# Expert rows of V split between TensorE and VectorE by columns in place of by rows

### What is the reference?

```python
def peer(xn, w_pq, sub_keys1, sub_keys2, expert_u, expert_v):
    ...
    def one(args):
        x_c, e_c, g_c = args
        u = expert_u[e_c]
        a = jnp.einsum('td,thkd->thk', x_c, u).astype(jnp.float32)
        w = (g_c * jax.nn.gelu(a, approximate=False)).astype(x_c.dtype)
        return jnp.einsum('thk,thkd->td', w, expert_v[e_c])
    ...

def reference(...):
    ...
        h = h + peer(rms_norm(h, g_ffn[l]), w_pq[l], sub_keys1[l], sub_keys2[l], expert_u[l], expert_v[l])
    return rms_norm(h, g_final)
```

### What does the change do?

Every one of a head's 16 V rows is now split by columns. TensorE multiplies columns 0 to 1023 of all 16 rows (two banks in place of four), VectorE adds columns 1024 to 2047. The eight diagonal matrices in memory become a ring of eight for 16 uses, so that ScalarE waits for TensorE before it writes numbers 8 to 15. A slot is free for the next head's U row when both engines have used it. The squares and the residual of the final norm follow the halves.

```diff
@@ -39,7 +39,7 @@
 CROSS_HEADS = 4
 CB = KB // CROSS_HEADS
 ROUTER_HEADS, TOPK, NKEYS = 8, 16, 128
-ON_PE = TOPK // 2
+DIAGS = TOPK // 2
 NCH = 512
 UB = 2
 RING = 4
@@ -278,7 +278,7 @@
         gate_sum = [sb(f"gate_sum{n}", [P, 1]) for n in range(2)]
         gate_inv = [sb(f"gate_inv{n}", [P, 1]) for n in range(2)]
         counts = sb("counts", [P, TOPK])
-        diag = arena[:, EXTRA_AT:EXTRA_AT + ON_PE * P].rearrange("p (k n) -> p k n", k=ON_PE)
+        diag = arena[:, EXTRA_AT:EXTRA_AT + DIAGS * P].rearrange("p (k n) -> p k n", k=DIAGS)
 
         bank = [ctx.enter_context(nc.psum_tensor(f"bank{n}", [P, NCH], F32)) for n in range(8)]
 
@@ -501,8 +501,8 @@
                         if v:
                             hold(pool, dotted, head * TOPK + k + 1, passed)
                         elif not isinstance(head, int) or head:
-                            semaphore, at = (combined, k) if k < ON_PE else (added, k - ON_PE)
-                            hold(pool, semaphore, (head - 1) * ON_PE + at + 1, passed)
+                            pool.wait_ge(combined, (head - 1) * TOPK + k + 1)
+                            hold(pool, added, (head - 1) * TOPK + k + 1, passed)
                         elif k < EARLY:
                             hold(pool, weights_used, L_pq.u0 + PER_CHUNK + LEAD + 1 + LEAD * k, passed)
                         elif k in first_waits:
@@ -772,9 +772,11 @@
 
                 act.wait_ge(weighted, head + 1)
                 if not isinstance(head, int) or head:
-                    act.wait_ge(combined, head * ON_PE)
-                for k in range(ON_PE):
-                    act.activation(diag[:, k, :], ident[:, :], ACT.Copy,
+                    act.wait_ge(combined, head * TOPK)
+                for k in range(TOPK):
+                    if k >= DIAGS:
+                        act.wait_ge(combined, head * TOPK + k - DIAGS + 1)
+                    act.activation(diag[:, k % DIAGS, :], ident[:, :], ACT.Copy,
                                    scale=weight[:, k:k + 1]).then_inc(diagonal, 1)
 
             gates(0, 0)
@@ -795,8 +797,11 @@
 
             def out_squares(t):
 
-                for c in range(CHUNKS):
-                    act.wait_ge(residual, 3 + CHUNKS * t + c)
+                for n, c in enumerate((2, 3, 0, 1)):
+                    if n == 0:
+                        act.wait_ge(added, heads // T * (t + 1) * TOPK)
+                    elif c < 2:
+                        act.wait_ge(residual, 3 + CHUNKS // 2 * t + c)
                     ins = act.activation(scr[:, t, c * NCH:(c + 1) * NCH], h[:, t, c * NCH:(c + 1) * NCH], ACT.Square,
                                          accum_out=out_ssq[:, CHUNKS * t + c:CHUNKS * t + c + 1])
                 ins.then_inc(squares, 1)
@@ -1128,7 +1133,7 @@
                 r.wait()
 
                 if not isinstance(head, int) or head >= 2:
-                    dve.wait_ge(combined, (head - 1) * ON_PE)
+                    dve.wait_ge(combined, (head - 1) * TOPK)
                 r.mark(dve.tensor_scalar(neg_best[parity][:, :], best[:, 0:1], -1.0, None, ALU.mult))
                 r.link(dve.scalar_tensor_tensor(out=expert_id[parity][:, :], in0=chosen[:, 0, :], scalar=float(NKEYS),
                                                 in1=chosen[:, 1, :], op0=ALU.mult, op1=ALU.add))
@@ -1155,6 +1160,11 @@
             for kind, j in AFTER_PQ:
                 step(kind, j)
 
+            def half(of, t):
+                if isinstance(t, int):
+                    return of[:, t, D // 2:D]
+                return of.rearrange("p t n -> p (t n)")[:, bass.ds(t * D + D // 2, D // 2)]
+
             def token(of, t):
                 return of[:, t, :] if isinstance(t, int) else of.rearrange("p t n -> p (t n)")[:, bass.ds(t * D, D)]
 
@@ -1170,7 +1180,7 @@
                 dve.wait_ge(gates_ready, head + 1)
                 r.link(dve.reciprocal(gate_inv[parity][:, :], gate_sum[parity][:, :]))
                 if not isinstance(head, int) or head:
-                    dve.wait_ge(diagonal, head * ON_PE)
+                    dve.wait_ge(diagonal, head * TOPK)
                 dve.wait_ge(activated, head + 1)
                 dve.scalar_tensor_tensor(out=weight, in0=act_out, scalar=gate_inv[parity][:, 0:1],
                                          in1=gate[parity][:, :], op0=ALU.mult, op1=ALU.mult).then_inc(weighted, 1)
@@ -1178,21 +1188,19 @@
             def adds(head, t):
 
                 dve.wait_ge(weighted, head + 1)
-                for k in range(ON_PE, TOPK):
+                cols = half(h, t)
+                for k in range(TOPK):
                     dve.wait_ge(rows_landed[k], 32 * head + 32)
-                    if not isinstance(head, int) or head or k > ON_PE:
-                        dve.wait_ge(added, head * ON_PE + k - ON_PE)
-                    dve.scalar_tensor_tensor(out=token(h, t), in0=expert_rows[:, SLOTS[k], :], scalar=weight[:, k:k + 1],
-                                             in1=token(h, t), op0=ALU.mult, op1=ALU.add).then_inc(added, 1)
+                    if not isinstance(head, int) or head or k:
+                        dve.wait_ge(added, head * TOPK + k)
+                    dve.scalar_tensor_tensor(out=cols, in0=expert_rows[:, SLOTS[k], D // 2:D], scalar=weight[:, k:k + 1],
+                                             in1=cols, op0=ALU.mult, op1=ALU.add).then_inc(added, 1)
 
             def finish(t):
 
-                dve.wait_ge(added, heads // T * (t + 1) * ON_PE)
-                for c in range(CHUNKS):
-                    if c == CHUNKS - 1:
-                        dve.wait_ge(combined, heads // T * (t + 1) * ON_PE)
-                    else:
-                        dve.wait_ge(summed, (CHUNKS - 1) * t + c + 1)
+                dve.wait_ge(added, heads // T * (t + 1) * TOPK)
+                for c in range(CHUNKS // 2):
+                    dve.wait_ge(summed, CHUNKS // 2 * t + c + 1)
                     at = slice(c * NCH, (c + 1) * NCH)
                     dve.tensor_tensor(h[:, t, at], h[:, t, at], bank[CHUNKS * t + c][:, :], ALU.add).then_inc(residual, 1)
                 dve.wait_ge(squares, NORMS.index(N_OUT + t) + 1)
@@ -1438,16 +1446,20 @@
 
             def combine(head, t, first=False, last=False):
 
-                for k in range(ON_PE):
+                for k in range(TOPK):
                     pe.wait_ge(rows_landed[k], 32 * head + 32)
-                    pe.wait_ge(diagonal, head * ON_PE + k + 1)
-                    for c in range(CHUNKS):
-                        ins = pe.matmul(bank[CHUNKS * t + c][:, :], diag[:, k, :],
+                    pe.wait_ge(diagonal, head * TOPK + k + 1)
+                    for c in range(CHUNKS // 2):
+                        ins = pe.matmul(bank[CHUNKS * t + c][:, :], diag[:, k % DIAGS, :],
                                         expert_rows[:, SLOTS[k], c * NCH:(c + 1) * NCH],
-                                        start=(first and k == 0), stop=(last and k == ON_PE - 1))
-                        if last and k == ON_PE - 1 and c < CHUNKS - 1:
+                                        start=(first and k == 0), stop=(last and k == TOPK - 1))
+                        if last and k == TOPK - 1:
                             ins.then_inc(summed, 1)
-                    ins.then_inc(combined, 1)
+                    if last and k == TOPK - 1:
+                        pe.wait_ge(summed, CHUNKS // 2 * (t + 1))
+                        pe.sem_inc(combined, 1)
+                    else:
+                        ins.then_inc(combined, 1)
 
             chunks_out(pe, L_pq.c0 + CHUNKS)
             groups_out(pe, n_groups)
```

### What does the profiler show before the change?

One profiled execution on the slowest core, in us unless ns is written; L12 is line 12 of the kernel. 1 busy time (PEld: TensorE's weight loads), 2 busy tenths in 40 slices (PEclk: granted clock), 3 DMA queues, 4 the chain that ended last, 5 costly groups with the idle time before them and its releaser, 6 DMA issues.

```text
span 2119.8 us, 16360 instructions
## 1 busy us (share of the span) xinstructions
PE 1321.2 (62%) x5019; PEld 900.5 (42%) x5019; DVE 1527.5 (72%) x1925; ACT 507.5 (24%) x821; POOL 911.1 (43%) x539
## 2 busy tenths in 40 slices
PE   8999999999999999235405415415415415415415
PEld 7888888888877888112202102102102102102102
DVE  5666655556445565997797797797797797797895
ACT  6545444454533453201101101101101101101101
POOL 2000000000000002677686686686686686686681
PEclk9999999999999999677657667657667657657667
DMA  8665444455553558999999999999999999999997
GB/s 273 197 182 184 152 149 147 139 173 184 175 178 108 187 172 320 422 388 422 422 422 422 422 422 422 422 422 422 422 422 422 422 422 422 422 422 422 421 422 322
DMA packets 148972, 684.20 MB, mean 323 GB/s; under 512 B 12888, under 2 KB 15280, under 8 KB 82864
## 3 DMA queue, kind: packets, MB, share of 16 engines
q0 software_dynamic: 73728, 536.90, 61.0%
q1 hardware_dynamic: 74304, 144.20, 21.4%
q10 hardware_dynamic: 880, 2.32, 0.3%
HBM read 681.28 MB, written 2.10 MB: 322 GB/s over the span
## 4 chain that ended last, share of the span: by engine, by line
PE 48%; DMA 22%; POOL 12%; issue 11%; DVE 5%; ACT 0%; POOLq 0%; SPq 0%; DVEq 0%; ACTq 0%
POOL arena L511 12%; PE bank L1256 11%; PE bank L1258 11%; PE bank L1257 11%; DMA arena<-in_expert_v_dram,expert_id 11%; DMA arena<-in_expert_u_dram,expert_id 11%; PE bank L1445 9%; DVE arena L1165 2%; DVE h L1185 2%; PE bank L1361 1%; PE bank L1368 1%; PE bank L1379 1%; PE bank L1325 1%; DMA arena<-in_w_in_dram 1%; PE bank L1329 0%
## 5 line engine op out<-in xcount | busy, mean ns | idle before, releaser
L1445 PE MATMUL bank<-arena 128*128 128x512 f32 x1024 | 478.7, 631 | 769.9 <-ACT arena L777 769.9
L511 POOL DMA_INDIRECT arena<-in_expert_u_dram,expert_id x256 | 458.2, 1790 | 1050.0 <-issue 803.3
L1445 PEld LDWEIGHTS bank<-arena 128*128 128x128 f32 x1024 | 206.8, 204 | 1041.1 <-ACT arena L777 590.6
L1165 DVE CUSTOM_DVE_ANT_0 arena<-arena 128x2048 f32<-128x2048 f32 x256 | 582.5, 2291 | 35.0 <-DMA arena<-in_expert_u_dram,expert_id 33.4
L855 DVE TENSOR_TENSOR w_lo<-arena,w_hi 128x1024 fp32r<-128x1024 f32 (+1 forms) x266 | 322.8, 1214 | 317.9 <-ACT w_hi L566 316.6
L511 POOL DMA_INDIRECT arena<-in_expert_v_dram,expert_id x256 | 437.3, 1708 | 79.9 <-issue 77.7
L1185 DVE SCALAR_TENSOR_TENSOR h<-arena,h 128x2048 f32 (+1 forms) x128 | 301.1, 2352 | 167.5 <-DMA arena<-in_expert_v_dram,expert_id 150.4
L566 ACT CAST w_hi<-arena 128x1024 fp32r<-128x1024 f32 (+1 forms) x266 | 275.8, 1037 | 324.4 <-PE bank L1258 308.7
L1256 PE MATMUL bank<-w_hi,xt_a_hi 128*128 128x512 f32 (+1 forms) x768 | 306.3, 399 | 0.2 <-DVE xt_a_lo L845 0.2
L1258 PE MATMUL bank<-w_hi,xt_a_lo 128*128 128x512 f32 (+1 forms) x768 | 298.3, 388 | 0.0
L1257 PE MATMUL bank<-w_lo,xt_a_hi 128*128 128x512 f32 (+1 forms) x768 | 297.6, 388 | 0.0
(11 more groups left out here) (190 smaller groups left out, 931.1 us busy)
## 6 DMA issues: line engine op xcount, KB each, us to landing
arena<-in_w_in_dram SPq DMA_DIRECT2D x56, 512.0 KB, 4.2
arena<-in_w_cv_dram SPq DMA_DIRECT2D x32, 512.0 KB, 3.7
arena<-in_w_ck_dram SPq DMA_DIRECT2D x32, 512.0 KB, 3.7
arena<-in_w_out_dram SPq DMA_DIRECT2D x32, 512.0 KB, 3.8
arena<-in_w_cq_dram SPq DMA_DIRECT2D x32, 512.0 KB, 3.8
arena<-in_w_co_dram SPq DMA_DIRECT2D x32, 512.0 KB, 3.7
arena<-in_w_pq_dram SPq DMA_DIRECT2D x32, 512.0 KB, 3.9
arena<-in_expert_u_dram,expert_id POOLq DMA_INDIRECT x256, 23.9
```

The source lines that it names most:

```text
L511: pool.indirect_dma_start(out=expert_rows[:, SLOTS[k], :], out_offset=None, in_=table[:, :], in_offset=bass.IndirectOffsetOnAxis(ap=expert ...
L1165: dve.tensor_tensor_reduce(expert_rows[:, SLOTS[k], :], expert_rows[:, SLOTS[k], :], mt_rows[:, 0, :], 1.0, 0.0, ALU.mult, ALU.add, act_in ...
L1445: ins = pe.matmul(bank[CHUNKS * t + c][:, :], diag[:, k, :], expert_rows[:, SLOTS[k], c * NCH:(c + 1) * NCH], start=(first and k == 0), st ...
```

### What were the times without the change?

| what | before |
|---|---|
| time, median of 3 runs | 2121.5 us (2121.3 to 2122.18) |
| profiled execution: its time, its span | 2121.6 us, 2119.8 us |
| PE busy | 1321.2 us (62%) |
| DVE busy | 1527.5 us (72%) |
| ACT busy | 507.5 us (24%) |
| POOL busy | 911.1 us (43%) |
| gathers' queue, share of 16 engines | 61.0%, 536.90 MB |
| chain that ended last | PE 48%, DMA 22%, POOL 12%, issue 11%, DVE 5% |
| granted TensorE clock, mean | 0.814 |

### What was expected?

The prediction took the transfers to bound the expert stage, with no change per head and a gain only at the end. Its sum was 2121.5 - 1.2, about 2120.3 us, range 2118.2 to 2124.

### What happened to the run time?

New time over old: 0.9981, so close to no change.

The kernel after takes 2117.69 us (median of 18 runs, 2117.16 to 2119.05), the kernel before 2121.53 us (18 runs, 2121.02 to 2123.71): 3.84 us less, ratio 0.9981 with a 95% interval of 0.9975 to 0.9987. A second set of 11 runs of the same kernel gave 2117.45 us.

A forecast was written before the change was run, and what follows sets the result against it.

The forecast's parts named there:

- The transfers set the pace, and compute matters only where the queue runs dry, and at the end.: Expert stage: DMA share is 1.01 at 422 GB/s over a head; VectorE works 52 of 65 us, TensorE 31.
- A gather is issued about 24 us before it lands, and that backlog hides either pace; no change per head.: Every head: V rows come free at the pace of landings, 2.49 us, or TensorE's, 1.7 to 3.4 us; no change expected.
- The arithmetic: Slot release in the new kernel: one row lands in 2.49 us; TensorE needs 3.4 us a row at the lower clock.
- The end gives back 0.5 to 2 us: After the last row: a 1.25 us add in place of 2.35 us, and two bank additions in place of four.
- The shorter add: At the end: the last row's add covers 1024 columns, not 2048, taking 1.25 us in place of 2.35 us.
- In head 14 ScalarE stands behind the diagonals, the first U gather of head 15 goes out at about 2020 us, 21 us late, inside the backlog.: Head 14: ScalarE's squares for the first token tile wait behind diagonal matrices 8 to 15, to about 2009 us.
- The adds, expected about 2018 us: Head 14: VectorE finishes the first token tile before its adds, so they start about 2018 us.
- the dot products of head 15, expected some 8 us late: Head 15: its dots start some 8 us late and catch up before the last V row.
- The way to slower that was named: Head 15: late U gathers miss the backlog's end, DMA engines idle 4 to 6 us, 2126 us; slower had chance 0.10.

### Why was the prediction right and wrong?

The prediction said 2120.3 us (2118.2 to 2124), with a chance of 0.84 for within 0.2%; the kernel takes 2117.69 us, 3.84 us less than before. It is faster by a little under 0.2%, below the range.

The main cause, which the prediction did not have: **the change closes a gap in the transfers at the change from head 0 to head 1.** There, from 900 to 940 us, the kernel before moved 377 GB/s, the kernel after 422. In the kernel before TensorE combined whole rows 0 to 7 of V, one in 3.43 us, and a slot took its next U row only then, while the DMA engines finish one gather in 2.49 us; with a gather landing only 8.2 us after its issue, they ran dry between 914 and 926 us. With half a row for each engine the gathers of head 1 go out 1.4 us apart, and the engines stay fed. With half of TensorE's products left out for seven of its eight rows of head 0, and everything else as before, the kernel took 2117.98 us, 3.44 us less. With that work put back into head 0 of the changed kernel it took 2120.63 us, about 3 us more than without. The second cause is the shorter end, 1.8 us; against the two stands about 1 us of cost whose place is open.

Point by point:

- *The transfers set the pace, and compute matters only where the queue runs dry, and at the end.* Right, and it is the rule by which the result is to be read. From 940 to 2098 us both kernels move 422 GB/s.
- *A gather is issued about 24 us before it lands, and that backlog hides either pace; no change per head.* This is the step that failed. The 24 us are the median over 256 gathers, and the window that it goes with lies at 1585 to 1650 us, where head 9 gives way to head 10. The step is true there (25.2 us, and 422 GB/s with the gathers 3.43 us apart) and false at the first change of heads, where the median from issue to landing was 8.2 us. The page before showed it: its rates by slices of 53 us read 422, 388, 422 GB/s about 900 us, the only dip of over 1 GB/s between the first and the last slice of the stage. The arithmetic was in the prediction too, 3.4 us a row against 2.49 us, but for the new kernel at the lower clock; in the old one TensorE took as long at the full clock, with twice the columns.
- *The end gives back 0.5 to 2 us*, 1.2 us in the sum. The place was right and the size at its upper edge, so this term of the sum was 0.6 us too small: from the last landing to the output 7.85 us before, 6.05 us after, 1.8 us. With the end alone shortened the kernel took 2119.50 us, 1.92 us less. The shorter add gave 1.08 us, as was said. The other 0.7 us did not come from the two bank additions that are gone, as these run beside ScalarE's squares; they came from the first square, which no longer waits for a bank addition. TensorE's last row took 1.98 us at the full clock, and held the second bank addition up by 0.13 us, off this path.
- *In head 14 ScalarE stands behind the diagonals, the first U gather of head 15 goes out at about 2020 us, 21 us late, inside the backlog.* Right: it went out at 2017.10 us, 19 us later than before, and the DMA share stayed at 1.01. The adds, expected about 2018 us, began at 2015.02 us, and the dot products of head 15, expected some 8 us late, began 6.4 us late (2037.05 against 2030.69). With the order in ScalarE changed so that it went out at 2004 us, the kernel took 2117.73 us against 2117.45 us. The way to slower that was named, this gather missing the end of the backlog, did not happen.

The Trainium skill, Perfetto Trace Analysis, section Optimization Strategy, says to look for the gaps on the engine that binds, within the stretch of interest, and for the semaphore that ends them. This trace agrees: one gap of the transfers, 4.3 us wide in bytes, was worth 2.8 to 3.4 us, while from 1585 to 1650 us, where they have no gap, VectorE's busy time rose from 52 to 54 of 65 us and TensorE's from 31 to 32, and the transfers stayed at 422 GB/s.

What stays open: the two causes alone, built into the kernel before, gave 2116.69 us, 0.8 to 1.0 us less than the kernel after. With the gap present the same comparison gives 1.1 us (2119.50 us for the row split with the short end, 2120.63 us for the column split). With the gap present the runs of the two do not overlap (2118.80 to 2119.83 us against 2120.20 to 2121.60); without it they do (2115.96 to 2117.25 us against 2116.68 to 2119.20). The 95% intervals of the ratios, 1.3 to 2 us to either side, overlap in both cases. So the column split seems to cost about 1 us, with or without the gap. It lies ahead of the last landing, as the stretch behind it is 6.05 to 6.07 us in these four kernels, and changing the order in head 14 did not give it back. Its place wasn't found.

### What carries over to other kernels?

When transfers bind, judge a change of the buffers' release by the smallest backlog of the run, not by the median: look at the first round, where prefetch has had no time to build up, and at every slice whose rate dips. Compare the pace at which slots come free with the pace at which the transfers fill them, for the slowest consumer; a split by columns gives each row a release after half the work, a split by rows a release after all of it. And measure the stretch behind the last landing: what can't start before it is paid in full. Here it became 1.8 us shorter, and that alone took 1.9 us off the time.

### What did the runs show of the hardware?

The bytes do not end together with the last landing. Windows of the kernel after:

```profile
2100.00:2102.00 2.00, 1.54 (x4) 0.38 (x2) 0.83 (x2) 0.00 (x0) 0.00 (x0) 1.00 0.44 184
2102.00:2104.00 2.00, 1.98 (x4) 0.68 (x4) 1.28 (x1) 0.00 (x0) 0.00 (x0) 1.00 0.08 33
2104.00:2106.00 2.00, 1.52 (x5) 0.68 (x4) 1.28 (x1) 0.00 (x0) 0.00 (x0) 1.00 0.06 25
```

From 2102 to 2106 us the share is 0.06 to 0.08, which is that of about one engine of the 16, and the last row landed at 2106.90 us, 5 us after most of the bytes. In the second trace of the same kernel it landed at 2104.95 us, so this tail differs between executions. The kernel before:

```profile
2102.00:2104.00 2.00, 0.41 (x1) 0.00 (x0) 1.87 (x2) 0.00 (x0) 0.00 (x0) 1.00 0.99 414
2104.00:2106.00 2.00, 0.00 (x0) 0.00 (x0) 1.87 (x2) 0.00 (x0) 0.00 (x0) 1.00 0.37 156
```

From 2098 us to 2108 us it still moved 2.85 MB (285 GB/s), the kernel after 1.34 MB (134 GB/s), so its bytes end about 3.6 us later; but its last row landed only 0.75 us later, at 2107.65 us. The Trainium skill, DMA: Bandwidth & Descriptors, section Why a DMA increments its semaphore by 16 and not by 1, says that the engines of a transfer finish independently and only the full count means that the data has landed; a landing set by one late engine agrees with it. So a gap of 4.3 us in the bytes need not move the last landing by as much; this may be a reason why closing it moved the time by 2.8 to 3.4 us, but no run shows it.
